# Expert blocks 3 to 5 transposed from their fetched rows, a fourth place for split weights from the fourth piece on, and one more landing buffer for one piece

**Profiler page.** How to read it: one execution, slowest core, us unless ns; L and a number is a source line. 1 busy time by engine, 2 the same in 40 slices (tenths; PEclk the granted TensorE clock), 3 DMA queues, 4 the chain that set the end, 5 groups by cost and what they waited for, 6 DMA issues and landing times.

```text
span 1082.6 us, 17152 instructions
## 1 busy us (share of the span) xinstructions
PE 1070.2 (99%) x7044; PEld 957.6 (88%) x7044; DVE 726.8 (67%) x814; ACT 617.7 (57%) x731; POOL 50.2 (5%) x41
## 2 busy tenths in 40 slices
PE   9999999999999999999999999999999999999997
PEld 7998889999989999998898777889999978878886
DVE  7954665865766544545765648895455678899995
ACT  7653369674465444443673437775444467877773
POOL 0600100000000000000000000000000002000000
PEclk9999999999999999999999999999999999999999
DMA  8552254554655555555346433434446457999992
GB/s 314 196 187 77 87 183 167 204 211 170 229 179 196 196 194 194 194 192 196 117 156 215 159 98 112 156 120 154 163 161 230 160 200 274 356 378 381 364 402 92
DMA packets 31921, 216.92 MB, mean 200 GB/s; under 512 B 4304, under 2 KB 4560, under 8 KB 6384
## 3 DMA queue, kind: packets, MB, share of 16 engines
q1 hardware_dynamic: 29824, 211.93, 54.9%
q0 software_dynamic: 1616, 2.66, 0.7%
q10 hardware_dynamic: 416, 1.39, 0.3%
HBM read 215.44 MB, written 3.67 MB: 202 GB/s over the span
## 4 chain that ended last, share of the span: by engine, by line
PE 93%; DVE 5%; ACT 1%; issue 1%; DMA 0%; POOLq 0%; DVEq 0%; ACTq 0%
PE bank L567 28%; PE bank L569 28%; PE bank L568 27%; PE bank L628 2%; DVE wlo L1642 1%; PE bank L1039 1%; PE bank L961 1%; PE bank L943 1%; DVE last_lo L1642 1%; DVE wlo L1645 1%; PE bank L709 0%; PE bank L688 0%; PE bank L874 0%; PE bank L1091 0%; PE bank L706 0%
## 5 line engine op out<-in xcount | busy, mean ns | idle before, releaser
L1645 DVE TENSOR_TENSOR wlo<-raw,whi 128x2048 fp32r<-128x2048 f32 x138 | 317.7, 2307 | 167.8 <-ACT whi L1125 167.6
L1125 ACT ACTIVATE whi<-raw 128x2048 fp32r<-128x2048 f32 (+1 forms) x168 | 319.4, 1906 | 134.9 <-PE bank L569 132.7
L567 PE MATMUL bank<-normedT_hi,whi 128*128 128x256 f32 x640 | 177.6, 278 | 0.0
L568 PE MATMUL bank<-normedT_lo,whi 128*128 128x256 f32 x640 | 177.0, 277 | 0.0
L569 PE MATMUL bank<-normedT_hi,wlo 128*128 128x256 f32 x640 | 177.0, 276 | 0.0
L1125 ACT ACTIVATE buf<-bank 128x512 f32<-128x512 f32 (+5 forms) x147 | 70.9, 526 | 156.7 <-PE bank L569 128.1
L567 PE MATMUL bank<-xT_hi,whi 128*128 128x256 f32 (+1 forms) x448 | 127.1, 284 | 0.8 <-issue 0.8
L568 PE MATMUL bank<-xT_lo,whi 128*128 128x256 f32 (+1 forms) x448 | 126.3, 282 | 0.0
L569 PE MATMUL bank<-xT_hi,wlo 128*128 128x256 f32 (+1 forms) x448 | 126.3, 282 | 0.0
L567 PEld LDWEIGHTS bank<-normedT_hi,whi 128*128 128x128 f32 x640 | 120.2, 188 | 1.0 <-issue 0.6
L568 PEld LDWEIGHTS bank<-normedT_lo,whi 128*128 128x128 f32 x640 | 120.2, 188 | 0.7 <-issue 0.2
(11 more groups left out here) (396 smaller groups left out, 2227.1 us busy)
## 6 DMA issues: line engine op xcount, KB each, us to landing
raw<-weights_dram SPq DMA_DIRECT2D x175, 1024.0 KB, 5.0
buf<-weights_dram SPq DMA_DIRECT2D x24, 1024.0 KB, 8.0
buf<-x_dram SPq DMA_DIRECT2D x2, 512.0 KB, 4.1
buf<-mem_dram ACTq DMA_DIRECT2D x1, 1024.0 KB, 8.9
token_rows<-buf SPq DMA_DIRECT2D x1, 1024.0 KB, 8.6
buf<-final_w_dram POOLq DMA_DIRECT2D x1, 512.0 KB, 3.8
con<-consts_dram SPq DMA_DIRECT2D x1, 486.0 KB, 8.8
buf<-small_w_dram SPq DMA_DIRECT2D x1, 432.0 KB, 11.4
```

Source lines behind the costliest of these rows:

```text
L567: E.matmul(out_, lh, rh, start=start, stop=False)
L568: E.matmul(out_, lh, rl, start=False, stop=False)
L1125: return S.activation(out_, in_, func, **kw)
L1645: V.tensor_tensor(wlo[:, n % SLOTS, :], raw[:, n % SLOTS, :], whi[:, n % SLOTS, :].bitcast(f32), sub).then_inc(piece_split, 1)
```

**Old kernel.**

| | us |
|---|---|
| median of three runs | 1084.66 |
| profiled execution, its own time | 1084.64 |
| span of the profiled execution | 1082.6 |
| PE busy in the span | 1070.2 (99%) |
| DVE busy | 726.8 (67%) |
| ACT busy | 617.7 (57%) |

**Reference program.**

```python
g_sel = jnp.argmax(hf @ w_r1 + b_r1, axis=-1)          # one of 4 groups for each token
e_prob = softmax of the 4 expert logits of that group;  top 2 of them, renormalised
combine = one weight for each token and expert, 0 for the experts not chosen
hid = jax.nn.silu(jnp.einsum('nd,edf->nef', hf, w_gate)) * jnp.einsum('nd,edf->nef', hf, w_up)
hid = hid * combine[..., None]
out = jnp.einsum('nef,efd->nd', hid, w_down)            # 16 experts, 1024 -> 256 -> 1024
```

**Change tried.** Five edits, which belong together:

- Blocks 2 to 4 of `XG` are no longer picked by one-hot matmuls. PE transposes them from the rows that the indirect DMAs have fetched into `OWN[2]`, `OWN[3]` and `OWN[4]` (`rest_turned`): three transposes of 128x128 for each of the eight portions, 24 in all. The portions are made in passes 4, 5 and 6 (three, three and two) instead of passes 0 to 3, and their split on ACT and DVE moves with them.
- The indirect DMAs fetch blocks 2, 3, 4 first, then 0 and 1, and the first waits until piece 5 has been split.
- The fourth split place is free once the four portions of blocks 0 and 1 are made, so it is used from piece 3 on; from piece 4 on the place is that of piece u-4.
- Piece 5 lands in `buf[6]`, which is unused after the routing matmuls and which becomes `OWN[2]` and `OWN[3]`; the five raw buffers then go round without it, so that piece 6 takes the buffer of piece 0, and so on, one piece later than before.
- On ACT and DVE the passes in which the portions are split have `expert_silu` and `expert_hidden` ahead of the feed of the next pass's second piece; these are now passes 4 to 6 on ACT (1 to 3 before) and up to 6 on DVE (up to 5 before).

The core of the diff (line numbers in the new file are some ten higher):

```diff
+ONCE = RAWS
 def raw_of(u):
-    return (M0 + u) % SLOTS if u < SLOTS else u if u < RAWS else raw_of(u - RAWS)
+    return (M0 + u) % SLOTS if u < SLOTS else u if u <= ONCE else raw_of(u - RAWS - (u < ONCE + 1 + RAWS))
-FOURTH = AT[1, 4]
+FOURTH = SLOTS
+REST = {4: range(0, 3), 5: range(3, 6), 6: range(6, KT)}
...
+                elif u == ONCE:
+                    sp.wait_ge(route_part, 1)
                 else:
-                    sp.wait_ge(piece_split, M0 + u + 1 - (SLOTS if u < SLOTS else RAWS))
+                    sp.wait_ge(piece_split, M0 + before(u) + 1)
...
-            def gather_rest(first, last):
-                pe.wait_ge(slotted, 2)
-                for k in range(first, last):
-                    gather(begin(f"xb.{k}")[:, 0:3 * P], k, 2 * P, SLOTTED).then_inc(gathered, 1)
+            def rest_turned(p):
+                pe.wait_ge(rest_gathered, 16 * 3)
+                for k in REST[p]:
+                    b = begin(f"xb.{k}")
+                    for i in range(3):
+                        last = E.transpose(b[:, i * P:(i + 1) * P], OWN[2 + i][:, k * P:(k + 1) * P], ident)
+                    last.then_inc(gathered, 1)
...
-            gather_rest(0, 2)
             expert_turn(0)
             for p in range(1, PASSES):
                 expert_up(p)
-                if p <= 3:
-                    gather_rest(2 * p, 2 * p + 2)
+                if p in REST:
+                    rest_turned(p)
                 expert_down(p - 1)
...
-                        act.wait_ge(gathered, 4 + KT)
+                        act.wait_ge(gathered, 4)
...
+            pool.wait_ge(piece_split, M0 + ONCE + 1)
-            for blk in range(BLOCKS):
+            for blk in (2, 3, 4, 0, 1):
```

More of the change, by code:

```diff
@@ L49, with before @@
 NU = M0 + len(USES)
+ONCE = RAWS
 def raw_of(u):
-    return (M0 + u) % SLOTS if u < SLOTS else u if u < RAWS else raw_of(u - RAWS)
+    return (M0 + u) % SLOTS if u < SLOTS else u if u <= ONCE else raw_of(u - RAWS - (u < ONCE + 1 + RAWS))
+def before(u):
+    return u - SLOTS if u < SLOTS else max(v for v in range(u) if raw_of(v) == raw_of(u))
 def raw_laps(u):
@@ L289, in program @@
         SW = tuple(t[:, :].rearrange("p (k c) -> p k c", k=KT) for t in (swhi, swlo))
-        piece_loaded = [sem(f"piece_loaded{s}") for s in range(RAWS)]
+        piece_loaded = [sem(f"piece_loaded{s}") for s in range(RAWS + 1)]
         piece_high = sem("piece_high")
@@ L345, in program @@
         rows_stored, tokens_ready, rows_gathered = sem("rows_stored"), sem("tokens_ready"), sem("rows_gathered")
+        rest_gathered = sem("rest_gathered")
         out_row = sem("out_row")
@@ L436, in program @@
         TOKEN = place("token", fixed_at[-1] + starts[4] + 1216, 8, u32)
-        RAW = [raw[:, s, :] for s in range(SLOTS)] + [buf[5][:, 0:PW], buf[1][:, 0:PW]]
+        RAW = [raw[:, s, :] for s in range(SLOTS)] + [buf[5][:, 0:PW], buf[1][:, 0:PW], buf[6][:, 0:PW]]
         last_split = split_pair("last", (starts[2] + HELD, starts[3] + HELD), PW)
@@ L1601, in _, with rest_high @@
             feed(act, M0 + 2)
-            def rest_high(first, last):
-                for k in range(first, last):
+            def rest_high(p):
+                for k in REST[p]:
                     act.wait_ge(gathered, 4 + k + 1)
@@ L1614, in _ @@
             for p in range(PASSES):
-                if p in (1, 2, 3):
+                if p in REST:
                     expert_silu(p)
-                    rest_high(2 * p, 2 * p + 2)
+                    rest_high(p)
                 if p + 1 < PASSES:
                     feed(act, M0 + AT[1, p + 1])
-                if p not in (1, 2, 3):
+                if p not in REST:
                     expert_silu(p)
-                if p == 0:
-                    rest_high(0, 2)
                 feed(act, M0 + AT[2, p])
@@ L2295, in expert_hidden, with rest_low @@
                 V.scalar_tensor_tensor(HDM, SLM, share[:, min(p // 4, GROUPS), p % 4:p % 4 + 1], banks[6][:, 256:512], mult, mult).then_inc(moe_hid, 1)
-            def rest_low(first, last):
-                for k in range(first, last):
+            def rest_low(p):
+                for k in REST[p]:
                     dve.wait_ge(xb_high, k + 1)
@@ L2307, in own_added @@
                 if blk == 0:
-                    dve.wait_ge(rows_gathered, 16 * BLOCKS)
+                    dve.wait_ge(rows_gathered, 16 * 2)
                 for c in range(2):
@@ L2329, in _ @@
             for p in range(1, PASSES):
-                if p <= 5:
+                if p <= max(REST):
                     expert_hidden(p)
@@ L2333, in _ @@
                     feed(dve, M0 + AT[1, p + 1])
-                if p > 5:
+                if p > max(REST):
                     expert_hidden(p)
-                if p <= 3:
-                    rest_low(2 * p, 2 * p + 2)
+                if p in REST:
+                    rest_low(p)
                 feed(dve, M0 + AT[2, p])
@@ L2382, in _ @@
             pool.wait_ge(tokens_ready, 1)
-            for blk in range(BLOCKS):
+            pool.wait_ge(piece_split, M0 + ONCE + 1)
+            for blk in (2, 3, 4, 0, 1):
                 pool.indirect_dma_start(OWN[blk], None, token_rows, bass.IndirectOffsetOnAxis(ap=TOKEN[:, blk:blk + 1], axis=0), bounds_check=T - 1, oob_is_err=False)\
-                    .then_inc(rows_gathered, 16)
+                    .then_inc(rest_gathered if blk >= 2 else rows_gathered, 16)
             def own_stored(blk):
```

1 line of the change is left out of this document (removed).

**After the run.** Run time stayed within half a per cent, up by 0.3%.

The changed kernel takes 1087.32 us, the median of 18 runs, against 1084.33 for the kernel before in the same runs: a ratio of 1.003, 95% interval 1.0024 to 1.0036. That is 3.0 us more: a small difference, but its interval leaves out no change. Two of the 18 executions ran in a slower state of the chip (1181.48 and 1786.57 us, mean granted clock 0.85 and 0.56) and are left out of the ratio; the median of the other 16 is 1087.21. The forecast was 1085.0 and its likeliest case 1084 to 1086; the time came out above that case and inside the range of 1082 to 1088. The profiled execution took 1087.31 us.

The account below looks back on a forecast made before the run. With PE, DVE and DMA nearly full, turn 7 decides: PE saves 4.23, spends 2.64, loses about 3.7 in new waits, no longer has the old 1.1; DVE's list gives 1084.64 + 0.3 = 1085.0, range 1082.0 to 1088.0.

Parts of the forecast that it names:

- likeliest case: Whole kernel: turn 7 within a microsecond of 972.4, time 1084 to 1086 us; chance 0.66.
- Step 1: One-hot portions leave PE: pass 0's pair worth nothing, three pairs in passes 1 to 3 save 4.23 us.
- Step 2: 24 transposes on PE in passes 4 to 6, 0.11 us each, cost 2.64 us.
- Step 3: Splits moved on DVE and ACT: DVE's list starts after ACT's piece 15 at 942.22, putting turn 7 at 972.4.
- The term: Turn 7, set by DVE's list after ACT's piece 15, comes 0.3 us later than before.
- Step 4: Transfers: row fetches land by 930, piece 15 at about 936 with 4 us of cover; nothing added.
- The clock: PE's waits before turn 0 and in passes 4 and 7: a fall to half clock would lose 1.7 us; chance 0.10.
- The third rival: The clock falls once in pass 0, +2.0 us, 1086.7; once more at turn 7, 1088.3; chance 0.10.
- larger form: The clock falls in pass 0 and once more at turn 7: +3.7 us, 1088.3.
- PE's saving: Rival: turn 7 at 968.7, 3.35 us earlier, 1081.3 us; chance 0.12.
- Late weights: Rival: row fetches delay the weights, piece 15 lands at 943, turn 7 at 975.2, +3.1 us, 1087.7; chance 0.07.

Follow-up runs that it names:

- e2: The changed kernel with seven filler matmuls on zeros before turn 0 and eight before turn 7; 1084.87 us, ratio 1.0011 to the kernel before.
- e1: The changed kernel with seven filler matmuls on zeros before turn 0 only; 1084.38 us, ratio 1.001 to the kernel before.
- e3: The changed kernel with fillers before turn 0, and DVE computing every pass's hidden tile before the next pass's second piece; 1082.24 us, ratio 0.9986.
- e5: The changed kernel with fillers before turn 0, DVE's hidden tile first in all passes and ACT's second piece before the portions; 1080.99 us, ratio 0.997.
- e4: The changed kernel with fillers before turn 0, and ACT in passes 4 to 6 rounding the second piece before the portions; 1083.97 us, ratio 0.9999.
- e10: The changed kernel with eight filler matmuls before turn 7 only, none before turn 0; 1086.27 us, ratio 1.0024 to the kernel before.
- e11: The changed kernel with eight filler matmuls before turn 7 only, run again unchanged for a second profile; 1086.14 us.
- e12: The changed kernel with seven filler matmuls before turn 0 only, run again unchanged for a second profile; 1087.59 us.

**Why the prediction was right, and where it fell short.**

**Step 1, right.** Turn 0 to turn 3 takes 25.35 in e2, where nothing disturbs it; forecast 25.29. The pair of pass 0 was worth nothing to turn 0. What it was worth to the clock is the error below.

**Step 2, right.** The transposes follow each other at 0.11 (938.07 to 938.40 are three).

**Step 3, right.** ACT rounded piece 15 behind silu and portions until 941.97; DVE waited for it and then ran its list; PE waited 1.06 for the sum of block 0 and 1.72 before turn 7 (forecast about a microsecond and some 2). The start of the list, 35.14 after turn 0 by the forecast, was 36.53 in the change (942.00 - 905.47) and 34.97 in e2, so it is the fall in pass 0 that makes it later (in e2, without that fall, the list starts 0.2 before the forecast). The term was + 0.3 and measured + 0.4 (65.44 against 65.00).

**Step 4, right in what it cost, wrong in a sign.** Pieces 11 to 14 were rounded as they landed (piece 14 after 1.56 of waiting for DMA, at 934.74), where I had said that no rounding would wait for DMA before 958; the last row fetch, issued at 922.12, landed 12.8 us later, at 934.9, not by 930. Between 915 and 920 DMA moved 217 GB/s, less than the 274 to 379 of the earlier trace rows. None of it reached PE: piece 15 landed at 937.2 and was due at 940.0. Behind turn 7 this execution has one late weight more, at turn 15: ACT waited 1.12 for the piece, PE 0.35 for DVE behind it, and turn 14 to 15 takes 8.94 instead of 8.43. None of the other profiles has that; they take 8.41 to 8.43 there.

**The clock, the step that failed.** Its price was right (1.7; measured 1.65 and 1.72), its places were right (turn 0 and turn 7), and its chance was not: 0.10, for what the profile shows and for what, by the mean clock, 15 of 16 executions had: at least two falls. The third rival came in its larger form, which was priced at 1088.3. That the time still lies inside the range is partly luck: the base of 1084.64 was an execution with an early fall of its own, some 1.6 us that the change's profiled execution did not have, and four of the 16 executions (1088.3 to 1089.1) lie above the range.

The argument against the rival was the routing window, where PE idled 1.6 us in all at full clock. That row was misread. PE's timeline of the kernel before in that window; L619 is `spin`, the same filler on zeros that e1 uses:

```profile
890.26 1.25 PE L619 MATMUL bank<-idle 128*128 128x512 bf16 x5
...
892.23 1.68 PE L619 MATMUL bank<-idle 128*128 128x512 bf16 x7
894.67 0.35 PE L1039 MATMUL bank<-pick,zrows_hi 128*128 128x256 f32 x1 [0.75 <-DVE pick L2245]
```

12 of the row's 20 matmuls are fillers that the kernel before already had in these waits. The 1.6 us are what was left beside them, in three waits of which the longest has 0.75; turn 0 and turn 7 had 1.63 and 1.72 in one piece with nothing in it. So the row is no evidence that an unfilled wait costs no clock. That it is the length in one piece which decides is not shown either: no run varies it, and the early falls come without a wait (last section).

The Trainium skill, TensorE: Matmul & The Clock Gate, Part 4: PE-mode transpose, which says that a transpose does not count as busy time of PE in the same way, was weighed in the prediction for passes 4 to 6. The clock stayed full there: with some 1.1 us of transposes and the wait of 1.06 next to each other (947.54 to 949.74), none of the nine profiles that have both shows a fall there. The runs don't contradict the page, but the falls came elsewhere. The same page, Part 1, What's actually happening, says that the window in which activity is watched runs freely and does not start with the kernel; that the same wait seems to bring a fall in some executions of e1 and not in others would agree with it.

**The rivals.** PE's saving was not kept (1081.3) in the change, as argued; e3 and e5 show that it takes the other order of ACT and DVE, which that rival had named as its condition. Late weights did not hold turn 7.

**What to carry to other kernels.**

Work that a wait seems to hide may itself be what keeps TensorE's clock up: before taking such work off a waiting PE, look at the wait that it leaves, and price half of a low-clock stretch into the forecast with a real chance. When an item moves within two engines' lists, replay both lists to the next meeting point; here that came out within 0.2 us (65.44 against 65.3), and it also showed which two swaps would pay. Before a stretch is taken as proof that idle time costs no clock, see what stands in its waits: in the routing window it was 12 fillers.

**What the runs showed that I had not expected.**

Of the profiles in which a wait of 1.6 to 1.8 us before turn 0 or turn 7 has no filler (the change twice, e1, e4, e10, e11, e12), each shows a fall at it, seven of seven. By the mean clocks it still does not come in every execution: at most 5 of 11 of e1, at most 10 of 12 of e10. A fall also came among the small matmuls of the attention's beginning, in four of the profiles (at 111, 123 and twice at 136 us), and this seems to be what sorts the executions of the kernel before into some near 1083.2 us and some near 1084.6. No wait brought these on: in all four the profile shows no idle time of PE in the 7 us before, where the prediction spoke of gaps. What did stays open. With seven matmuls on zeros in the wait (1.69 us), none of the eight profiles that have them shows a fall at turn 0.
